# Six token norms by chunks of 364 tokens, started beside the next products, with the norm's factor applied to the products

### Which function is being tuned?

```python
def rmsnorm(x, g):
    y = xf * lax.rsqrt(jnp.mean(xf * xf, axis=-1, keepdims=True) + EPS)
    return (y * g.astype(jnp.float32)).astype(x.dtype)

def swiglu(x, w1, w3, w2):                      # D_FF = 2816
    return (jax.nn.silu(x @ w1) * (x @ w3)) @ w2

def sandwich_layer(x, mix_fn, P):
    f1 = swiglu(rmsnorm(x, P['g_ffn1_pre']), P['ffn1_w1'], P['ffn1_w3'], P['ffn1_w2'])
    x = x + 0.5 * rmsnorm(f1, P['g_ffn1_post'])
    o, st = mix_fn(rmsnorm(x, P['g_mix_pre']))  # h @ w_in, two attentions, m @ w_out
    x = x + rmsnorm(o, P['g_mix_post'])
    f2 = swiglu(rmsnorm(x, P['g_ffn2_pre']), P['ffn2_w1'], P['ffn2_w3'], P['ffn2_w2'])
    x = x + 0.5 * rmsnorm(f2, P['g_ffn2_post'])
    return x, st
```

### What does the change do?

Each stage now takes over the norms ahead of it. The functions of `entry_engines` work by chunks of 364 tokens: VectorE scales the earlier stage's result, GpSimd adds it to the residual stream, ScalarE splits the sum times the gain and squares it, VectorE makes the low part, and TensorE multiplies the chunk's unnormalized tokens with the first two pieces of weights and then sums the squares. The norm's factor (`r`) is applied later, to the products: in the feed-forward stages by two VectorE operations for each pair of products, in the projection when a tile leaves PSUM, which moves from ScalarE to VectorE. The squares of a stage's result are taken while its last products still run. `merge_up` splits the merged tokens and keeps them on chip for `merge_out`, and `x_kept` is stored after the first weights are loaded. The six gains are loaded once at the start, and the factor 0.5 is put on two of them. The store begins with the first chunk.

```diff
+def token_chunk(t, k, c):
+    return t[:, k, c * CH:(c + 1) * CH]
+
+def entry_engines(nc, G, sem, hh, hl, pre, r, post, on_dve=()):
...
+    def dve_root(dve, c):
+        dve.reciprocal(rms(c), rms(c)).then_inc(scale_ready, 1)
+    def dve_norm(dve, c):
+        dve.wait_ge(scale_ready, c + 1)
+        for k in range(KD):
+            x = token_chunk(G.f, k, c)
+            dve.scalar_tensor_tensor(x, x, gain(post, k), rms(c), ALU.mult, ALU.mult).then_inc(normed, 1)
+    def dve_adds(dve, c):
+        dve.wait_ge(normed, (c + 1) * KD)
+        for k in on_dve:
+            x = token_chunk(G.xT, k, c)
+            dve.tensor_tensor(x, x, token_chunk(G.f, k, c), ALU.add).then_inc(added_dve, 1)
+    def pool_adds(pool):
+        for c in range(NCH):
+            for k in on_pool:
+                x = token_chunk(G.xT, k, c)
+                pool.wait_ge(normed, c * KD + k + 1)
+                pool.tensor_tensor(x, x, token_chunk(G.f, k, c), ALU.add).then_inc(added, 1)
+    def act_split(act, c):
+        for k in range(KD):
+            x = token_chunk(G.xT, k, c)
+            if post:
+                wait_added(act, k, c)
+            act.activation(token_chunk(hh, k, c), x, ACT.Copy, scale=gain(pre, k)).then_inc(high, 1)
+            act.activation(token_chunk(G.f, k, c), x, ACT.Square).then_inc(resquared, 1)
+    def dve_low(dve, c):
+        for k in range(KD):
+            dve.wait_ge(high, c * KD + k + 1)
+            dve.scalar_tensor_tensor(token_chunk(hl, k, c), token_chunk(G.xT, k, c), gain(pre, k), token_chunk(hh, k, c).bitcast(F32),
+                                     ALU.mult, ALU.subtract).then_inc(low, 1)
+    def pe_sum(pe, c):
+        if c == 2:
+            pe.wait_ge(rooted, 1)
+        for k in range(KD):
+            pe.wait_ge(resquared, c * KD + k + 1)
+            last = pe.matmul(G.ps[:, 6 + c % 2, 0:CH], G.ones[:], token_chunk(G.f, k, c), start=(k == 0), stop=(k == KD - 1))
+        last.then_inc(square_sum, 1)
+    def act_root(act, c):
+        act.wait_ge(square_sum, c + 1)
+        act.activation(rms(c), G.ps[:, 6 + c % 2, 0:CH], ACT.Sqrt, bias=G.eps[:], scale=1.0 / D).then_inc(rooted, 1)
+    def dve_scale(dve, c):
+        dve.wait_ge(rooted, c + 1)
+        dve.reciprocal(chunks(r[:])[:, c, :], rms(c)).then_inc(r_ready, 1)
...
 def ffn(...):
-        norm_split(nc, G, f"{stage}n", g_pre, hh, hl, [f[:, k, :] for k in range(KD)], not first)
...
 block.gpsimd
+            if before:
+                entry.pool_adds(pool)
+            pool.wait_ge(entry.square_sum, NCH)
             pool.memset(f[:], 0.0).then_inc(f_cleared, 1)
 block.scalar
             def silu(g, m, c):
-                act.wait_ge(up1_ready, g * 6 + m * NCH + c + 1)
-                act.wait_ge(u_made, g * 6 + m * (c + 1))
-                act.activation(gate[:, c, :], G.ps[:, c, 0:CH], ACT.Silu).then_inc(gated, 1)
+                act.wait_ge(scaled1, g * 6 + m * NCH + c + 1)
+                act.activation(gate[:, c, :], gate[:, c, :], ACT.Silu).then_inc(gated, 1)
...
+            def square(o):
+                act.wait_ge(down_added[o % 2], (rounds - 1) * (KD // 2) + o // 2 + 1)
...
+                act.activation(tmp[o % 2][:] if o else G.rms[:], f[:, o, :], ACT.Square).then_inc(squared, 1)
+            w_hi(0, 0)
+            w_hi(0, 1)
+            entry.act_split(act, 0)
+            entry.act_split(act, 1)
+            entry.act_root(act, 0)
+            entry.act_split(act, 2)
+            entry.act_root(act, 1)
+            entry.act_root(act, 2)
...
+            for o in range(KD):
+                square(o)
+            for c in range(NCH):
+                act.wait_ge(f_summed, c + 1)
+                act.activation(chunks(G.rms[:])[:, c, :], G.ps[:, (6, 7, 0)[c], 0:CH], ACT.Sqrt, bias=G.eps[:], scale=1.0 / D)
 block.vector
+            def scale_gate(g, m, c):
+                dve.wait_ge(up1_ready, g * 6 + m * NCH + c + 1)
+                dve.tensor_tensor(gate[:, c, :], G.ps[:, c, 0:CH], chunks(r[:])[:, c, :], ALU.mult).then_inc(scaled1, 1)
+            def scale_up(g, m, c):
+                dve.wait_ge(up3_ready, g * 6 + m * NCH + c + 1)
+                dve.tensor_tensor(u[:, c, :], G.ps[:, 3 + c, 0:CH], chunks(r[:])[:, c, :], ALU.mult).then_inc(scaled3, 1)
             def u_mul(g, m, c):
...
-                dve.tensor_tensor(u[:, c, :], gate[:, c, :], G.ps[:, 3 + c, 0:CH], ALU.mult).then_inc(u_made, 1)
+                dve.tensor_tensor(u[:, c, :], u[:, c, :], gate[:, c, :], ALU.mult).then_inc(u_made, 1)
...
+            if before:
+                entry.dve_root(dve, 0)
+                entry.dve_norm(dve, 0)
+            w_lo(0, 0)
+            w_lo(0, 1)
+            if before:
+                entry.dve_root(dve, 1)
+            entry.dve_low(dve, 0)
+            if before:
+                entry.dve_norm(dve, 1)
+                entry.dve_root(dve, 2)
+            entry.dve_low(dve, 1)
+            if before:
+                entry.dve_norm(dve, 2)
+            entry.dve_scale(dve, 0)
+            entry.dve_low(dve, 2)
+            entry.dve_scale(dve, 1)
+            entry.dve_scale(dve, 2)
+            dve.wait_ge(entry.r_ready, NCH)
...
 block.tensor
+            def first_ups(c):
+                for k in range(KD):
+                    pe.wait_ge(entry.low, c * KD + k + 1)
+                    for j in range(2):
...
+                        for n, (a, b) in enumerate(PAIRS):
+                            last = pe.matmul(G.ps[:, 3 * j + c, 0:CH], w[a][:, j, k * P:(k + 1) * P], h[b][:, k, c * CH:(c + 1) * CH], ...)
...
+            for c in range(NCH):
+                first_ups(c)
+                entry.pe_sum(pe, c)
+            for j in range(2, 4):
+                up(0, j)
...
-        norm_add(nc, G, f"{stage}p", g_post, f, 0.5, [t[:] for t in tmp], not first)
...
 def project(nc, G):
-            norm_split(nc, G, "pjn", G.gains["g_mix_pre"], hh, hl, [tmp[:, i, :] for i in range(4)], True)
...
             load(0)
             load(1)
+            sp.wait_ge(entry.added, NCH * KD)
+            for k in range(KD):
+                sp.dma_start(G.x_kept[k], G.xT[:, k, :]).then_inc(x_stored, 16)
...
-                act.activation(chunks(z[0:cols, j, :]), G.ps[0:cols, 3 * j:3 * j + NCH, 0:CH], ACT.Copy).then_inc(z_copied[j], 1)
+                dve.tensor_tensor(chunks(z[0:cols, j, :]), G.ps[0:cols, 3 * j:3 * j + NCH, 0:CH], chunks(r[0:cols, :]),
+                                  ALU.mult).then_inc(z_copied[j], 1)
...
 def merge_up(nc, G):
-                    pool.dma_start(G.m[bass.ds(r * 2 + p, 1), :, :].rearrange("o p n -> (o p) n"), gate[:, 2 * p, :]).then_inc(m_out[p], 16)
+            def split_high(r, p):
+                act.wait_ge(m_made[p], r + 1)
+                act.activation(G.mh[:, 2 * r + p, :], gate[:, 2 * p, :], ACT.Copy).then_inc(m_high[p], 1)
+            def split_low(r, p):
+                dve.wait_ge(m_high[p], r + 1)
+                dve.tensor_tensor(G.ml[:, 2 * r + p, :], gate[:, 2 * p, :], G.mh[:, 2 * r + p, :].bitcast(F32), ALU.subtract).then_inc(m_low[p], 1)
...
 def merge_out(nc, G):
-                for k in range(KD):
-                    sp.dma_start(f[:, k, :], G.m[k]).then_inc(m_in[k], 16)
...
+        w, h = (wh, wl), (G.mh, G.ml)
...
-        norm_add(nc, G, "mop", G.gains["g_mix_post"], f, 1.0, [t[:] for t in tmp])
...
 def store_tokens(nc, G):
+        entry = entry_engines(nc, G, sem, None, None, None, None, "g_ffn2_post", (0, 4))
...
+        def _(dve):
+            for c in range(NCH):
+                entry.dve_root(dve, c)
+                entry.dve_norm(dve, c)
+                entry.dve_adds(dve, c)
 block.tensor
             for i in range(tiles):
+                c = (i * P + size(i) - 1) // CH
+                entry.wait_added(pe, 4, c)
+                entry.wait_added(pe, KD - 1, c)
```

More of the change, by code:

```diff
@@ L88, in _ @@
                 sp.dma_start(rows[0:size(i), i, :], src).then_inc(row_in[i], 16)
+        @block.scalar
+        def _(act):
+            for i, name in enumerate(GAINS):
+                act.dma_start(G.gain[:, i, :], G.gains[name]).then_inc(gains_in, 16)
         @block.gpsimd
@@ L155, in root_engines @@
[L155 to L169, removed]
@@ L219, in norm_add @@
[L219 to L268, removed]
@@ L276, in ffn @@
+def ffn(nc, G, stage, w1, w3, w2, pre, before):
     rounds = KF // 2
@@ L454, in ffn @@
-        norm_add(nc, G, f"{stage}p", g_post, f, 0.5, [t[:] for t in tmp], not first)
+        f, r = G.f, G.rms
+        raw = sb("raw", [P, 3, D], F32)
+        wh, wl = sb("wh", [P, 3, D], F32R), sb("wl", [P, 3, D], F32R)
+        uh, ul = sb("uh", [P, 2, NT], F32R), sb("ul", [P, 2, NT], F32R)
+        gate, u = chunks(tmp[0][:]), chunks(tmp[1][:])
+        sem = sem_maker(nc, ctx, stage)
+        entry = entry_engines(nc, G, sem, hh, hl, pre, r, before)
+        raw_in = [sem(f"raw_in{i}") for i in range(3)]
@@ new lines, in ffn, with piece_source, piece_buffer @@
+        w = (wh, wl)
+        h = (hh, hl)
```

(212 more changed lines are left out.)

475 lines of the change are left out of this document (189 added, 286 removed).

### Where does the old version spend its time?

One profiled execution on the slowest core, in us unless ns is written; L12 is line 12 of the kernel. 1 busy time (PEld: TensorE's weight loads), 2 busy tenths in 40 slices (PEclk: granted clock), 3 DMA queues, 4 the chain that ended last, 5 costly groups with the idle time before them and its releaser, 6 DMA issues. The chain is left out here.

```text
span 3776.6 us, 66022 instructions
## 1 busy us (share of the span) xinstructions
PE 3269.5 (87%) x25732; PEld 2979.3 (79%) x25732; DVE 1549.4 (41%) x3176; ACT 1069.6 (28%) x2088; POOL 557.4 (15%) x664
## 2 busy tenths in 40 slices
PE   3999999994599998679898788997793999999994
PEld 2999999993499998656666555666792999999994
DVE  5233233237111111546666676664417233223326
ACT  3121121112111111024444456774223121111211
POOL 2000000002000112313333204751003000000001
PEclk6999999997799999889999998998896999999997
DMA  2111111100464533859999710003611111111101
GB/s 82 39 44 50 39 44 46 43 28 0 139 149 136 172 99 107 271 219 351 358 350 355 254 45 1 13 2 89 203 34 34 39 44 39 50 44 35 54 28 48
DMA packets 286023, 394.19 MB, mean 104 GB/s; under 512 B 28433, under 2 KB 219570, under 8 KB 285746
## 3 DMA queue, kind: packets, MB, share of 16 engines
q1 hardware_dynamic: 254754, 309.30, 25.4%
q0 software_dynamic: 24144, 75.81, 5.6%
q10 hardware_dynamic: 6912, 6.29, 0.5%
HBM read 348.18 MB, written 47.27 MB: 105 GB/s over the span
## 5 line engine op out<-in xcount | busy, mean ns | idle before, releaser
L424 PE MATMUL ps<-f_hh,f_wh 128*128 128x364 f32 x2112 | 696.1, 330 | 81.8 <-DVE f_wl L369 81.8
L424 PE MATMUL ps<-f_hl,f_wh 128*128 128x364 f32 x2112 | 695.7, 329 | 0.0
L424 PE MATMUL ps<-f_hh,f_wl 128*128 128x364 f32 x2112 | 695.5, 329 | 0.0
L424 PEld LDWEIGHTS ps<-f_hh,f_wh 128*128 128x128 f32 x2112 | 398.0, 188 | 83.0 <-issue 83.0
L424 PEld LDWEIGHTS ps<-f_hl,f_wh 128*128 128x128 f32 x2112 | 398.4, 189 | 0.0
L424 PEld LDWEIGHTS ps<-f_hh,f_wl 128*128 128x128 f32 x2112 | 398.3, 189 | 0.0
L640 PE MATMUL ps<-pj_hh,pj_wh 128*128 128x364 f32 (+1 forms) x936 | 309.0, 330 | 68.4 <-DVE pj_wl L609 68.4
L369 DVE TENSOR_TENSOR f_wl<-f_raw,f_wh 128x1024 fp32r<-128x1024 f32 x132 | 157.2, 1220 | 506.1 <-ACT f_wh L343 495.5
L444 PE MATMUL ps<-f_uh,f_wl 128*128 128x364 f32 x1056 | 348.1, 330 | 0.0
L444 PE MATMUL ps<-f_ul,f_wh 128*128 128x364 f32 x1056 | 346.1, 328 | 0.0
L444 PE MATMUL ps<-f_uh,f_wh 128*128 128x364 f32 x1056 | 345.5, 327 | 0.0
(11 more groups left out here) (385 smaller groups left out, 5412.4 us busy)
## 6 DMA issues: line engine op xcount, KB each, us to landing
dpage<-cache_diff_kv SPq DMA_DIRECT2D x256, 512.0 KB, 8.0
f_raw<-ffn_w SPq DMA_DIRECT2D x132, 512.0 KB, 3.9
npage<-cache_nsa_kv POOLq DMA_DIRECT2D x256, 128.0 KB, 5.9
z_scratch<-pj_z POOLq DMA_DIRECT2D x38, 546.0 KB, 3.2
pages<-cache_nsa_kv SPq DMA_DIRECT2D x160, 128.0 KB, 4.2
pj_raw<-w_in SPq DMA_DIRECT2D x38, 512.0 KB, 4.4
mu_gate<-z_scratch SPq DMA_DIRECT2D x16, 546.0 KB, 4.6
pages<-cache_nsa_kv ACTq DMA_DIRECT2D x48, 128.0 KB, 5.8
```

The source lines that it names most:

```text
L424: last = pe.matmul(G.ps[:, s + c, 0:CH], w[a][:, j % 3, k * P:(k + 1) * P], h[b][:, k, c * CH:(c + 1) * CH], start=(k == 0 and n == 0), st ...
```

### How long did it take before?

| | before |
|---|---|
| median of 3 runs | 3784.63 us (3779.06 to 3786.71) |
| profiled execution | 3778.17 us, span 3776.6 us |
| TensorE matmul busy | 3269.5 us (87%) |
| VectorE busy | 1549.4 us (41%) |
| ScalarE busy | 1069.6 us (28%) |
| GpSimd busy | 557.4 us (15%) |

### What was predicted before the run?

TensorE was taken to bound the kernel, so only its gaps between stages could shrink: savings of 133 us less about 10 lost in feed-forward rounds leave 123, giving 3,662 us, range 3,615 to 3,712.

### Did it help?

The kernel now needs 3.8% less time.

The changed kernel takes 3638.47 us (median; 3635.69 to 3640.7), the kernel before 3781.85 us in the same comparison: ratio 0.9618, 95% interval 0.9606 to 0.963. The profiled execution took 3640.7 us with a span of 3638.8.

What follows compares the result with a forecast made beforehand.

Steps and rivals of the forecast that it cites:

- The mechanism that the prediction named: At the gaps between stages: products start after a third of the tokens, and the norm's factor goes on the products' results.
- A chunk costs some 17 us: Before the projection: VectorE products slowed beside GpSimd, which does every residual add, make a chunk cost some 17 us.
- First entry: Start of the kernel: 39.6 of the 81.8 us wait shrinks, but 24 sums of squares return to TensorE's path; 14 us saved.
- Projection: From the end of feed-forward 1 to the projection, 116 us with 24.34 busy: 60 us saved.
- Feed-forward 2: Before the second feed-forward stage: the same saving as before the projection, with a shorter wait of 42.2 us; 36 us saved.
- Output product: Before the output product: a weight load of about 14 of the 25.3 us wait stays; 11 us saved.
- Store: At the end: storing begins by chunks, about a third of the norm work comes under transposes and copies; 12 us saved.
- Feed-forward rounds: In 22 rounds: 12 more VectorE operations each, hidden except one of about 0.44 us; at most about 10 us lost.
- the strongest way to slower: In every feed-forward round: the longer chain holds TensorE by 7 us, 154 in all, giving 3,806 us; chance of slower 0.03.

### Why was the prediction right, and where its sum was not?

The prediction was 123 us less (3,662 us); 143.4 us less was measured (3638.47 us). It read the source of the gain right: TensorE is busy without a gap inside the feed-forward stages (791.70 of 791.70 us in the first), so there time can only come from the gaps between stages. The measured main cause is that between one stage's last product and the next one's first far less now stands in series. With squares, split, weights and products of the entries put back one after another, the kernel took 3719.9 us: 81.4 of the 143.4 us came back, 70.8 of them in the stages that the edit touches. No single link carries it. In the whole kernel (and in the touched stages alone) the squares taken after a stage's last product cost 33.8 us (29.1), a split that waits for the adds of all chunks 23.8 (17.8), products that wait for all splits 15.8 (7.8), and weights loaded after the norm 11.8 (19.9) beyond that. The 62 us that did not come back were not undone piece by piece; what the traces show of them follows the points. That the sum came within about 20 us is in part luck: the early squares (29.1 us), which had no term in it, made up for a wait for weights at the projection (17.9 us), which had none either.

Point by point:

- **The mechanism that the prediction named came short of the gain.** It put the savings at the entries down to products that start after a third of the tokens and to the factor that goes on the products. Starting by chunks was worth 23.8 us and running products beside the norm 15.8, both in a kernel whose projection waited for weights anyway, so that neither could show there. The factor was never moved back by itself. The prediction had no term for the dearest link, the squares taken under the last products: in the kernel before, VectorE's seven sums took 9.69 us after the last product, at three places, and TensorE waited 14.1 to 14.6 us for them each time.
- **A chunk costs some 17 us: right.** In the projection's entry VectorE started the norm of its three chunks at 856.3, 873.8 and 888.1 us, 17.5 and 14.3 apart.
- **First entry: 14 us predicted, 25.2 found.** The prediction let only the 39.6 us wait for weights shrink. TensorE also waited 14.44 us for the first norm's own sum. Now it waits 10.3 us for the first split and 4.8 for weights. Part of that is taken back, as predicted: TensorE's busy time in this stretch, with the sums of squares in its path, rose from 68.64 to 81.92 us.
- **Projection: 60 us predicted, 50.6 found.** The missing part is a wait of 24.2 us for the weights of the third tile, which stood behind eight stores of 546 KB in one queue. Requesting the weights first cut that wait to 5.6 us and the kernel to 3624.5 us; the stretch then saves 68.5 us, more than predicted. The order of loads after the first ones was in the diff, and the prediction did not follow it.
- **Feed-forward 2: 36 us predicted, 43.5 found with the output product ahead of it.** The early squares of the output product are in this: with the squares taken after the last product again, 7.6 us came back here.
- **Output product: 11 predicted, 12.2 found.** TensorE's wait for weights there is now 13.0 us where 25.3 us went to merged tokens reloaded from memory, and the profile shows nothing of them any more.
- **Store: 12 predicted, 11.7 found, for another reason.** The prediction gave it to the store's start by chunks. With the squares alone put back, the end took 65.5 us against 66.1 before: the squares are nearly all of it.
- **Feed-forward rounds: at most 10 us lost predicted, none found.** VectorE's load in one stage rose from 243.20 to 313.10 us while the stage went from 740.0 to 738.9. TensorE was busy for 738.85 of the 738.90 us, so the operation added to the chain before the last down products held it nowhere. So the strongest way to slower, a longer chain in every round, did not happen at all.
- **Not foreseen: 6.5 us lost in compression and attention,** which the change does not edit. TensorE's waits for the pages of the differential cache are 22.5 us there, 17.0 before. Over the changed kernel and its six edits this part took 1126.8 to 1138.0 us, and 1123.0 before; whether it is the change or varies from run to run was not tried.

The 62 us that stay gone when the entries run in series lie in what that kernel keeps. Against the kernel before it is 11.8 us shorter in the first entry, 33.9 at the projection, 12.3 in the merge's stretch (merged tokens on chip; 12.2 in the changed kernel) and 13.4 from output product to feed-forward 2, and 15.0 longer in compression and attention. Two causes can be read from the traces. The tokens are no longer scaled a second time: before the projection scaling and splitting took 24.3 us (929.8 to 954.1), and in the kernel in series the split alone takes 12.9 (916.1 to 929.0). And `x_kept` (`x_scratch` in the rows) was stored ahead of the projection's first weights in the same queue, and is now stored behind them. Issues in that queue, in the kernel before and in the kernel in series (start, duration):

```profile
955.32 8.47 SPq L527 DMA_DIRECT2D x_scratch<-xT_before  x8
964.24 29.03 SPq L533 DMA_DIRECT2D pj_raw<-w_in  x4
```

```profile
929.00 3.10 SPq L574 DMA_DIRECT2D pj_raw<-w_in  x2
932.14 8.21 SPq L582 DMA_DIRECT2D x_scratch<-xT_before  x8
```

Behind the stores the first load landed 24.6 us after its issue, and ahead of them 3.7; the first product came 35.6 us after the last split in the kernel before, and 4.7 in the kernel in series. The prediction had no term for this move either. Neither of the two was undone alone, nor were the fewer blocks and barriers and the gains loaded once, so how these share the rest stays open.

The granted clock of the whole span rose from 0.937 to 0.954. In the gap before the projection TensorE stood at 0.61 on average, between its levels of 1.2 and 2.4 GHz; from 845 to 907 us of the changed kernel it stood at 0.81. No run separates this from the shorter gaps.

### What carries over to other kernels?

When a stage boundary is long, list the chain of operations between the last and the next product and ask of each link whether it must wait for the one before: reductions can run under the last products, weights can be loaded and split ahead, and a factor for each token can go on the product where another engine has slack. Price each link by the rows of its own seam, since a link behind a longer wait pays nothing, as the start by chunks did behind the stores. In a queue that feeds the next stage, put its next loads ahead of bulk stores: here, done for two more loads, that gave another 14 us on top of the change's 143.

### What did the runs show of the hardware?

- **VectorE and GpSimd slow each other, and either can come first.** In the projection's entry eight products of 364 columns took 8.35 us on VectorE beside GpSimd's adds and 4.14 in the next chunk. There the adds paid: the first of them took 4.30 us instead of about 1.2, and the eight 12.25 instead of 9.5. The Trainium skill, "SBUF — State Buffer", section "SBUF: two separate sides", says that a VectorE operation with two inputs in that memory and a GpSimd operation that reads it hold the shared port pair exclusively and the loser is blocked. The trace agrees, and shows that the loser can be held out over a row of operations, not only one.
- **Loads behind large stores in one queue wait for them.** TensorE's wait for the weights was 24.2 us when they were requested behind eight stores and 5.6 when ahead of them. The Trainium skill, "DMA: Bandwidth & Descriptors", section "Queues, rings and completion order", says that each DMA engine consumes a ring's descriptors in order; the two runs agree.
- **VectorE's reciprocal is dear:** 2.4 us for 364 columns, where a product of the same size takes about 0.5 (4.14 for eight).
